# Squares of the query heads: column sums on TensorE replaced by transposes and row sums on ScalarE

## Chip, core and metric

The kernel runs on one core of one Trainium2 chip. The metric is the time of one execution in microseconds (us). In this text PE is TensorE (PEld its weight loads), ACT is ScalarE, DVE is VectorE, POOL is GpSimd and SP is SyncE, which issues DMA. The program runs two layers of an encoder trunk over 768 tokens (a prompt of 512 and a sample of 256), and the change touches a stretch of about 180 us in the second layer.

## What is computed

Everything is float32. Only the mixer of the second layer matters here: queries and keys of each head are divided by the root of their mean square over the 128 features of the head, turned by rotary angles, and used in softmax attention. Eight query heads share two key heads.

```
def rms_norm(x, gain):
    y = xf * lax.rsqrt(jnp.mean(xf * xf, axis=-1, keepdims=True) + NORM_EPS)
    return (y * gain.astype(jnp.float32)).astype(x.dtype)

def c_mixer(x, norm_g, w_in, qn_g, kn_g, w_out):
    h = rms_norm(x, norm_g)
    q, k, v = jnp.split(h @ w_in, [ATTN_HEADS * HEAD_DIM, (ATTN_HEADS + KV_HEADS) * HEAD_DIM], axis=-1)
    q = rms_norm(q.reshape(b_, s_, ATTN_HEADS, HEAD_DIM), qn_g)
    k = rms_norm(k.reshape(b_, s_, KV_HEADS, HEAD_DIM), kn_g)
    ...
    q = apply_axial_rope(q, ang_row, ang_col)
    k = apply_axial_rope(k, ang_row, ang_col)
    ...
        sc = jnp.einsum('bqkgd,bskd->bkgqs', qblk, k).astype(jnp.float32) * scale
        pr = jax.nn.softmax(sc, axis=-1).astype(v.dtype)
        return jnp.einsum('bkgqs,bskd->bqkgd', pr, v)
    ...
    return x + o @ w_out
```

## The kernel before

**Layout.** Activations stand with the 128 features of a tile on the partitions and the 768 tokens along the free dimension. A projection is cut into units: one unit gives 128 output features for all tokens. Each operand is split into a high and a low part, so one product is three matmuls (`product3`, L574 to L576), and a unit is 8 feature tiles times 2 halves of 384 tokens times 3 matmuls = 48 matmuls. The high part of a weight is copied by ACT (L1127), the low part is a subtraction on DVE (L1491).

**The stretch of the heads.** `C_UNITS` lists 15 units: two keys, two values, eight queries (q0 to q7) and three early units of the output projection ("o"), which are shorter because they use only 5 or 6 of the 8 tiles. Each unit is cut into 8 slots of 6 matmuls (3 or 6 in an "o" unit). After each slot PE runs what the table `PLAN` holds for that slot: `between(slot)`. ACT and DVE walk through the same slots with their own parts of the same entries, each strictly in order. Engines meet only through semaphores, so a wait of one instruction holds everything behind it on its engine.

**A head.** The unit of head i ends with slot 8(n+1)-1, n being its place in `C_UNITS`; below, "step s" of head i is slot 8(n+1)+s. At step 0 DVE writes the second half of the head from PSUM into `T[2 + i % 2]` (L1948), and ACT squares the whole tile into `T[1]` (L1399, `head_evacuate`). At step 2 PE sums the squares over the features: six matmuls with a 128x128 block of squares as the stationary operand and a column of ones as the moving one (L1009, `head_sums`), into bank 3 of `misc_ps`. Then ACT takes the root (L1408, `head_root`) and DVE the reciprocal `q_scale` (L1958). The scale is applied within the softmax: DVE multiplies the row maximum by it (L1982) and ACT uses it in the exponential (L1427).

**What else stands in the same steps.** Attention of a head runs one unit and more behind its projection. The six score steps r = 0 to 5 of head i-2 stand in steps -5 to 0 of head i (that is how the slots fall: 8(n+1)+11+r of their own head). Probabilities are transposed by PE (L1032, `flip`) and copied by ACT into `probs_t` or `sample_t` (L1436, `flipped`) three slots later, so flip r=3 stands in step 1 of head i, r=4 in step 2 and r=5 in step 3; the large product with the values (L1042) stands in step 3 too. Head 0 and head 1 have no attention of earlier heads beside them. ACT's exponential and its root use different function tables, and the program holds an `ACT_TABLE_LOAD` at each change between them.

Of the kernel before, what the change touches and what calls it, by code (L numbers as in the profile page):

```python
# [222 lines left out]
for _i, (_n, _kind, _j) in enumerate(QK):  # L223
    _at = 8 * (_n + 1)
    if _kind == "q":
        for _r in range(HEAD_STEPS):
            _put(_at + 11 + _r, "scores", _j * HEAD_STEPS + _r)
        for _r in range(HEAD_STEPS):
            _put(_at + 12 + _r, "softmax", _j * HEAD_STEPS + _r)
    _put(_at + 2, "sums", _i)  # L230
    if _kind == "k":
        _put(_at + 5, "broadcast", _i)
    _put(_at + (6 if _kind == "k" else 4), "turn", _i)
    _put(_at + 8, "split", _i)
# [20 lines left out]
def trunk_kernel(nc, x_prompt, x_sample, ab_w_in, ab_w_out, c_w_in, c_w_out, w_gate, w_up, w_down,  # L255
                 columns, up_pad, tables, rope, dft, y_prompt, y_sample):
    ctx = ExitStack()
    with ctx:
# [36 lines left out]
        expsum = at("expsum", [2, 2], fresh(32))  # L295
        assert place[0] <= nc.sbuf_usable_end, (place[0], nc.sbuf_usable_end)
# [132 lines left out]
        silu_done, prod_done, act_hi, act_lo = sem("silu_done"), sem("prod_done"), sem("act_hi"), sem("act_lo")  # L429
        qk_sq, turn_landed, turn_scaled, rope_gained = sem("qk_sq"), sem("turn_landed"), sem("turn_scaled"), sem("rope_gained")  # L430
# [140 lines left out]
        def _(pe):  # L571
# [432 lines left out]
            def head_sums(i):  # L1004
                pe.wait_ge(qk_sq, i + 1)
                bank = 3 if QK[i][1] == "q" else 0
                pe.wait_ge(root_done, CHAIN["qk"] + i)
                for m in range(TT):
                    last = pe.matmul(misc_ps[:, bank, 2 * m:2 * m + 2], T[1][:, m * P:(m + 1) * P], ones[:, :],  # L1009
                                     start=True, stop=True)  # L1010
                last.then_inc(colsum_done, 1)

# [33 lines left out]
            def between(slot):  # L1046
                for what, i in PLAN.get(slot, ()):
                    if what == "sums":
                        head_sums(i)
                    elif what == "broadcast":  # L1050
# [56 lines left out]
        def _(act):  # L1107
# [293 lines left out]
            def head_root(i):  # L1401
# [4 lines left out]
                if QK[i][1] == "q":  # L1406

                    act.activation(root[:, g % 2, :], misc_ps[:, 3, 0:2 * TT:2], ACT.Sqrt,  # L1408
                                   bias=cols[:, COL["eps_sum"]:COL["eps_sum"] + 1]).then_inc(root_done, 1)
                else:  # L1410
                    act.activation(root[:, g % 2, :], misc_ps[:, 0, 0:2 * TT:2], ACT.Sqrt, scale=1.0 / HD,
                                   bias=cols[:, COL["eps"]:COL["eps"] + 1]).then_inc(root_done, 1)
# [40 lines left out]
            for slot in range(SLOTS):  # L1453
# [6 lines left out]
                if slot % 8 == 0 and j in UNIT_OF:  # L1460
                    act.wait_ge(unit_read, reads(BASE["c"] + j))
                    head_evacuate(UNIT_OF.index(j), BASE["c"] + j)
                for what, i in PLAN.get(slot, ()):
                    if what == "sums":
                        head_root(i)
                    elif what == "split":
# [15 lines left out]
        def _(dve):  # L1482
# [450 lines left out]
            def evacuate_half(j, half):  # L1933
# [8 lines left out]
                else:  # L1942
                    i = UNIT_OF.index(j)
                    if i >= 2:
                        dve.wait_ge(qk_sq, i - 1)
# [54 lines left out]
            for slot in range(SLOTS):  # L2000
# [5 lines left out]
                for what, i in PLAN.get(slot, ()):  # L2006
                    if what == "sums":
# [151 lines left out]
```

## Time and profile before

| what | value |
|---|---|
| median of 3 runs | 1636.93 us (1633.57 to 1638.05) |
| the profiled execution | 1636.16 us |
| its span in the trace | 1633.3 us |
| PE busy | 1594.1 us, 98% of the span |
| DVE busy / ACT busy | 64% / 41% |
| granted TensorE clock | 0.997 of full speed |

The span is the time from the first to the last instruction; the profiled execution is 2.9 us longer than its span and 0.8 us below the median. The chain of work that ended last is 92% PE. All differences below are made against the profiled execution. Matmuls overlap, so the start of one to the start of the next tells what it costs, not its duration.

### The profile page before, as it was taken

The numbers are of one execution on the slowest core, as the hardware profiler recorded it, in microseconds if no ns is written. First come the engines' busy times: TensorE is split into PE (matmuls) and PEld (weight loads), VectorE is DVE, ScalarE is ACT, GpSimd is POOL, SyncE is SP. The second block draws the span as 40 slices with busy tenths as digits, with TensorE's granted clock in tenths as the row PEclk, the third lists the DMA queues.
The fourth block names the chain that finished last, engine by engine and source line by source line (L and its number), as shares of the span: only waits on it lengthen the run. The fifth ranks groups of instructions, "written<-read, shape, count | busy, mean of one in ns | idle before, by whom it ended". The sixth has DMA issues, their size and how long they took to land.

```text
span 1633.3 us, 23688 instructions
## 1 busy us (share of the span) xinstructions
PE 1594.1 (98%) x9384; PEld 1544.4 (95%) x9384; DVE 1046.8 (64%) x1620; ACT 662.2 (41%) x1068; POOL 81.1 (5%) x50
## 2 busy tenths in 40 slices
PE   6999899999999999999999999999999999999998
PEld 5999889989999999999999888798999999999998
DVE  5433665776775587477654666677677747756764
ACT  4532224453343244144332666555424414423431
POOL 3000100000000000000122221000000000000000
PEclk9999999999999999999999999999999999999999
DMA  4122002222222122212223211031231221221222
GB/s 139 52 65 53 26 26 66 60 70 62 69 76 78 58 72 85 71 52 72 84 69 91 56 41 39 12 91 53 65 89 54 84 71 52 72 84 52 78 78 77
DMA packets 197293, 108.11 MB, mean 66 GB/s; under 512 B 5536, under 2 KB 195104, under 8 KB 197184
## 3 DMA queue, kind: packets, MB, share of 16 engines
q1 hardware_dynamic: 195520, 104.61, 22.8%
q8 instruction: 75, 1.23, 0.3%
q0 software_dynamic: 288, 1.57, 0.3%
q10 hardware_dynamic: 1376, 0.42, 0.1%
q14 instruction: 34, 0.28, 0.1%
HBM read 99.51 MB, written 3.15 MB: 63 GB/s over the span
## 4 chain that ended last, share of the span: by engine, by line
PE 92%; DVE 4%; ACT 1%; issue 1%; DMA 1%; ACTq 0%; DVEq 0%
PE unit_ps L574 15%; PE unit_ps L576 14%; PE unit_ps L575 14%; PE unit_ps L875 13%; PE unit_ps L876 13%; PE unit_ps L877 13%; PE unit_ps L1042 2%; PE misc_ps L1009 1%; PE misc_ps L574 1%; PE misc_ps L576 1%; PE misc_ps L575 1%; PE unit_ps L769 1%; DMA w_raw<-in_ab_w_in 1%; DVE w_lo L1491 1%; DVE negmax L1979 1%
## 5 line engine op out<-in xcount | busy, mean ns | idle before, releaser
L875 PE MATMUL unit_ps<-h_pair,w_hi 128*128 128x384 f32 x1232 | 412.9, 335 | 6.8 <-ACT t L1350 4.4
L877 PE MATMUL unit_ps<-h_pair,w_lo 128*128 128x384 f32 x1232 | 411.6, 334 | 0.0
L876 PE MATMUL unit_ps<-h_pair,w_hi 128*128 128x384 f32 x1232 | 411.6, 334 | 0.0
L574 PE MATMUL unit_ps<-pair_b,w_hi 128*128 128x384 f32 x960 | 322.8, 336 | 7.2 <-DVE w_lo L1491 5.0
L576 PE MATMUL unit_ps<-pair_b,w_lo 128*128 128x384 f32 x960 | 320.9, 334 | 0.0
L575 PE MATMUL unit_ps<-pair_b,w_hi 128*128 128x384 f32 x960 | 320.8, 334 | 0.0
L875 PEld LDWEIGHTS unit_ps<-h_pair,w_hi 128*128 128x128 f32 x1232 | 231.2, 188 | 9.5 <-ACT t L1350 5.7
L876 PEld LDWEIGHTS unit_ps<-h_pair,w_hi 128*128 128x128 f32 x1232 | 231.3, 188 | 0.0
L877 PEld LDWEIGHTS unit_ps<-h_pair,w_lo 128*128 128x128 f32 x1232 | 231.2, 188 | 0.0
L574 PEld LDWEIGHTS unit_ps<-pair_b,w_hi 128*128 128x128 f32 x960 | 180.2, 188 | 9.4 <-DVE w_lo L1491 6.3
L1127 ACT ACTIVATE w_hi<-w_raw 128x1024 fp32r<-128x1024 f32 (+3 forms) x83 | 78.7, 948 | 255.3 <-PE unit_ps L576 193.2
L575 PEld LDWEIGHTS unit_ps<-pair_b,w_hi 128*128 128x128 f32 x960 | 180.3, 188 | 0.4
L576 PEld LDWEIGHTS unit_ps<-pair_b,w_lo 128*128 128x128 f32 x960 | 180.2, 188 | 0.0
L1864 DVE TENSOR_TENSOR t<-unit_ps,rstd 128x768 f32<-128x768 f32 x63 | 60.3, 957 | 158.5 <-PE unit_ps L576 158.5
L574 PE MATMUL unit_ps<-pair_a,w_hi 128*128 128x384 f32 x448 | 153.4, 342 | 3.5 <-DVE x L1867 2.0
L576 PE MATMUL unit_ps<-pair_a,w_lo 128*128 128x384 f32 x448 | 150.6, 336 | 0.0
L575 PE MATMUL unit_ps<-pair_a,w_hi 128*128 128x384 f32 x448 | 150.6, 336 | 0.0
L1136 ACT ACTIVATE w_hi<-w_sum 128x512 fp32r<-128x512 f32 x132 | 82.9, 628 | 155.9 <-DVE w_sum L1505 85.3
L1494 DVE TENSOR_TENSOR w_lo<-w_sum,w_hi 128x512 fp32r<-128x512 f32 x132 | 91.0, 689 | 85.0 <-ACT w_hi L1136 85.0
L1491 DVE TENSOR_TENSOR w_lo<-w_raw,w_hi 128x1024 fp32r<-128x1024 f32 (+3 forms) x83 | 97.3, 1173 | 31.5 <-ACT w_hi L1127 29.4
L574 PEld LDWEIGHTS unit_ps<-pair_a,w_hi 128*128 128x128 f32 x448 | 84.8, 189 | 6.3 <-DVE w_lo L1491 2.4
L575 PEld LDWEIGHTS unit_ps<-pair_a,w_hi 128*128 128x128 f32 x448 | 84.8, 189 | 1.1
(255 smaller groups left out, 2045.9 us busy)
## 6 DMA issues: line engine op xcount, KB each, us to landing
w_raw<-in_w_gate SPq DMA_DIRECT2D x22, 512.0 KB, 3.9
w_raw<-in_w_up SPq DMA_DIRECT2D x22, 512.0 KB, 5.2
w_raw_more<-in_w_gate SPq DMA_DIRECT2D x22, 512.0 KB, 3.9
w_raw_more<-in_w_up SPq DMA_DIRECT2D x22, 512.0 KB, 5.2
w_raw<-in_w_down SPq DMA_DIRECT2D x24, 384.0 KB, 3.5
w_raw_more<-in_w_down SPq DMA_DIRECT2D x24, 384.0 KB, 3.5
w_raw<-in_ab_w_in SPq DMA_DIRECT2D x16, 512.0 KB, 4.0
w_raw<-in_c_w_in SPq DMA_DIRECT2D x12, 512.0 KB, 3.9
```

The source lines that it names most:

```text
L574: pe.matmul(out, w_hi, m_hi, start=start, stop=False)
L575: pe.matmul(out, w_hi, m_lo, start=False, stop=False)
L576: return pe.matmul(out, w_lo, m_hi, start=False, stop=stop)
L875: pe.matmul(out, hi, m_hi, start=starts and k == 0, stop=False, skip_group_check=True)
L876: pe.matmul(out, hi, m_lo, start=False, stop=False, skip_group_check=True)
L877: last = pe.matmul(out, lo, m_hi, start=False, stop=k == HK - 1, skip_group_check=True)
L1042: last = pe.matmul(values_bank[:, 0:ln], v_c[:, s0 // P + m, kv * HD:(kv + 1) * HD], probsT[a % 2][:, m, 0:ln], start=m == 0, stop=m == ln ...
L1127: act.activation(unit_hi(n)[:, 0:tiles, 0:used], raws[slot][:, 0:tiles, 0:used], ACT.Copy).then_inc(hi_split, 1)
L1136: act.activation(whi[:, HALF_AT[n], :, :], source, ACT.Copy).then_inc(hi_split, 1)
L1491: dve.tensor_tensor(unit_lo(n)[:, 0:tiles, 0:used], raws[RAW_AT[n][0][0]][:, 0:tiles, 0:used], unit_hi(n)[:, 0:tiles, 0:used].bitcast(F32) ...
L1494: dve.tensor_tensor(wlo[:, HALF_AT[n], :, :], product_source(n), whi[:, HALF_AT[n], :, :].bitcast(F32), ALU.subtract).then_inc(lo_split, 1)
L1864: dve.tensor_tensor(two(T[1][:, :]), down_banks(layer, f), rstd[:, :, :], ALU.mult).then_inc(y_scaled, 1)
```

## The change

For query heads, the square on ACT (L1399) and the column sums on PE (L1009) are gone. In their place PE transposes the head itself, so that tokens are on the partitions: four blocks of 128 tokens (the prompt) at step 1 and two (the sample) at step 2, both into bank 3 of `misc_ps`, the second over the columns of the first. ACT squares each 128x128 block from PSUM and lets the instruction sum its rows (`accum_out`) into the new small tile `q_sums`: four instructions at step 1, two at step 2. PE's second group waits until the first four squares are done (`q_summed`). The root moves to step 9 and the reciprocal to step 10, which are steps 1 and 2 of the next head. Keys stay as they were.

```
-    _put(_at + 2, "sums", _i)
     if _kind == "k":
+        _put(_at + 2, "sums", _i)
         _put(_at + 5, "broadcast", _i)
+    else:
+        _put(_at + 1, "prompt_sums", _i)
+        _put(_at + 2, "sample_sums", _i)
+        _put(_at + 9, "query_root", _i)
+        _put(_at + 10, "query_scale", _i)
...
+            def queries_turned(i, sample):
+
+                pe.wait_ge(unit_read, reads(BASE["c"] + UNIT_OF[i]))
+                if sample or i > KVH:
+                    pe.wait_ge(q_summed, 2 * (i - KVH) + sample)
+                for m in range(SEQ // P, TT) if sample else range(SEQ // P):
+                    at_column = m % (SEQ // P) * P
+                    last = pe.transpose(misc_ps[:, 3, at_column:at_column + P], T[2 + i % 2][:, m * P:(m + 1) * P], ident)
+                last.then_inc(colsum_done if sample else q_turned, 1)
...
+            def query_sums(i, sample):
+
+                g = CHAIN["qk"] + i
+                if sample:
+                    act.wait_ge(colsum_done, g + 1)
+                else:
+                    act.wait_ge(q_turned, i - KVH + 1)
+                    act.wait_ge(colsum_done, CHAIN["qk"] + KVH)
+                for m in range(SEQ // P, TT) if sample else range(SEQ // P):
+                    at_column = m % (SEQ // P) * P
+                    last = act.activation(T[1][:, m * P:(m + 1) * P], misc_ps[:, 3, at_column:at_column + P], ACT.Square,
+                                          accum_out=q_sums[:, i % 2, m:m + 1])
+                last.then_inc(q_summed, 1)
+
+            def query_root(i):
+
+                g = CHAIN["qk"] + i
+                act.wait_ge(inv_done, g - 1)
+                act.wait_ge(q_summed, 2 * (i - KVH + 1))
+                act.activation(root[:, g % 2, :], q_sums[:, i % 2, :], ACT.Sqrt,
+                               bias=cols[:, COL["eps_sum"]:COL["eps_sum"] + 1]).then_inc(root_done, 1)
...
-                if slot % 8 == 0 and j in UNIT_OF:
+                if slot % 8 == 0 and j in UNIT_OF[0:KVH]:
                     act.wait_ge(unit_read, reads(BASE["c"] + j))
                     head_evacuate(UNIT_OF.index(j), BASE["c"] + j)
...
                     i = UNIT_OF.index(j)
                     if i >= 2:
-                        dve.wait_ge(qk_sq, i - 1)
+                        if i - 2 < KVH:
+                            dve.wait_ge(qk_sq, i - 1)
+                        else:
+                            dve.wait_ge(colsum_done, CHAIN["qk"] + i - 1)
```

In the code `i` counts the two keys too, so the text's head 0 is `i == KVH`. The order of instructions on ACT around steps 0 to 3 of a head in the middle (heads 2 to 6), before. L1427 is the exponential of r=5, L1420 the high part of the previous head, L1399 the square, L1408 the root of this head:

```order
L1399 ACTIVATE t_73<-t_75 128x768
L1427 ACTIVATE upw,expsum<-misc_ps,negmax,q_scale 128x256
L1420 ACTIVATE pair_b<-t_76 128x768
L1436 ACTIVATE probs_t<-unit_ps 128x4x128
L1436 ACTIVATE sample_t<-misc_ps 128x2x128
L1408 ACT_TABLE_LOAD
L1408 ACTIVATE root<-misc_ps,cols 128x6
L1127 ACTIVATE w_hi<-w_raw 128x1024
L1436 ACTIVATE sample_t<-unit_ps 128x2x128
```

The same place in the changed kernel, where L1462 is the exponential, L1455 the high part, L1471 the copies of the flips, L1446 the root of the head before, L1437 the new squares and L1145 the weight copy:

```order
L1462 ACTIVATE upw,expsum<-misc_ps,negmax,q_scale 128x256
L1455 ACTIVATE pair_b<-t_77 128x768
L1471 ACTIVATE probs_t<-unit_ps 128x4x128
L1446 ACT_TABLE_LOAD
L1446 ACTIVATE root<-q_sums,cols 128x6
L1437 ACTIVATE t_74,q_sums<-misc_ps 128x128 x4
L1471 ACTIVATE sample_t<-misc_ps 128x2x128
L1437 ACTIVATE t_74,q_sums<-misc_ps 128x128 x2
L1145 ACTIVATE w_hi<-w_raw 128x1024
L1471 ACTIVATE sample_t<-unit_ps 128x2x128
```

The table load and the root now stand ahead of the four squares of the prompt, and the large square is gone. The order on PE at steps 2 and 3 of such a head, before (L1032 flips r=4, L1009 is the column sums, L1042 the product with the values):

```order
L1032 MATMUL misc_ps<-tab,sumsq 128x128 [waits pT_read,s_norm]
L1032 MATMUL misc_ps<-tab,sumsq 128x128
L1009 MATMUL misc_ps<-ones,t_73 128x2 [waits root_done,qk_sq]
L1009 MATMUL misc_ps<-ones,t_73 128x2 x5
L574 MATMUL unit_ps<-pair_a,w_hi 128x384
```

The changed kernel from the flip of step 1 on (L1048 is the flip, L1026 the new transposes, L581 to L583 the products of the slot):

```order
L1048 MATMUL unit_ps<-tab,t_78 128x128 [waits pT_read,s_norm]
L1048 MATMUL unit_ps<-tab,t_78 128x128 x3
L1026 MATMUL misc_ps<-tab,t_75 128x128 [waits q_summed,unit_read]
L1026 MATMUL misc_ps<-tab,t_75 128x128 x3
L581 MATMUL unit_ps<-pair_a,w_hi 128x384
L582 MATMUL unit_ps<-pair_a,w_hi 128x384
L583 MATMUL unit_ps<-pair_a,w_lo 128x384
...
L1048 MATMUL misc_ps<-tab,sumsq 128x128
L1026 MATMUL misc_ps<-tab,t_75 128x128 [waits q_summed,unit_read]
L1026 MATMUL misc_ps<-tab,t_75 128x128
```

Between the two groups of transposes PE has six matmuls of the unit and two flips; the second group waits for ACT's squares of the first.

## Rows read from the trace of the kernel before

**Rows 1.** The page: busy time of PE, and the chain that ended last
```profile
PE 1594.1 (98%) x9384; PEld 1544.4 (95%) x9384; DVE 1046.8 (64%) x1620; ACT 662.2 (41%) x1068; POOL 81.1 (5%) x50
...
PE 92%; DVE 4%; ACT 1%; issue 1%; DMA 1%; ACTq 0%; DVEq 0%
```

**Rows 2.** Windows: stretch, its length, busy of PE, PEld, DVE, ACT, POOL; clock, DMA
```profile
925.00:945.00 20.00, 20.00 (x113) 17.18 (x112) 13.41 (x34) 13.55 (x27) 3.63 (x2) 1.00 0.18 48
```

**Rows 3.** Timeline of PE, head 3, steps 1 to 3: start, duration, line, operation
```profile
934.88 0.60 PE L1032 MATMUL unit_ps<-tab,t 128*128 128x128 f32 x4
935.24 0.42 PE L574 MATMUL unit_ps<-pair_a,w_hi 128*128 128x384 f32 x1
...
936.37 0.38 PE L1032 MATMUL misc_ps<-tab,sumsq 128*128 128x128 f32 x2
936.59 1.40 PE L1009 MATMUL misc_ps<-ones,t 128*128 128x2 f32 x12
937.85 0.42 PE L574 MATMUL unit_ps<-pair_a,w_hi 128*128 128x384 f32 x1
```

**Rows 4.** Timeline of ACT, head 3, steps 0 to 3
```profile
934.15 0.84 ACT L1399 ACTIVATE t<-t 128x768 f32<-128x768 f32 x1
934.88 0.56 ACT L1427 ACTIVATE upw<-misc_ps,negmax,q_scale 128x256 f32<-128x256 f32 x1
935.33 0.20 ACT L1427 ACTIVATION_READ_ACCUMULATOR upw<-misc_ps,negmax,q_scale 128x1 f32 x1
935.42 0.84 ACT L1420 ACTIVATE pair_b<-t 128x768 fp32r<-128x768 f32 x1
936.16 0.59 ACT L1436 ACTIVATE probs_t<-unit_ps 128x512 f32<-128x512 f32 x1
...
937.19 1.28 ACT L1408 ACT_TABLE_LOAD   x1
938.49 0.27 ACT L1408 ACTIVATE root<-misc_ps,cols 128x6 f32<-128x6 f32 x1
938.65 1.05 ACT L1127 ACTIVATE w_hi<-w_raw 128x1024 fp32r<-128x1024 f32 x1
942.83 0.38 ACT L1436 ACTIVATE sample_t<-unit_ps 128x256 f32<-128x256 f32 x1 [3.13 <-PE unit_ps L1032]
```

**Rows 5.** Timeline of DVE, head 3: the maximum for exponential r=5, and the next scores
```profile
934.48 0.21 DVE L1982 TENSOR_SCALAR negmax<-negmax,q_scale 128x1 f32<-128x1 f32 x1
...
943.53 0.69 DVE L1979 TENSOR_REDUCE negmax<-misc_ps 128x1 f32<-128x512 f32 x1 [2.30 <-PE misc_ps L576]
```

**Rows 6.** Groups of ACT's instructions: busy, mean ns of one, idle before
```profile
L1436 ACT ACTIVATE probs_t<-misc_ps 128x512 f32<-128x512 f32 x16 | 9.5, 592 | 0.0
...
L1427 ACT ACTIVATE upw<-misc_ps,negmax,q_scale 128x256 f32<-128x256 f32 x8 | 4.5, 563 | 0.9 <-DVE negmax L1982 0.9
...
L1436 ACT ACTIVATE sample_t<-misc_ps 128x256 f32<-128x256 f32 x8 | 3.1, 387 | 0.2
...
L1123 ACT ACTIVATE turns<-w_raw 128x128 f32<-128x128 f32 x1 | 0.3, 312 | 5.7 <-PE unit_ps L576 5.7
```

**Rows 7.** Timeline of ACT: a copy that PE waits for
```profile
1136.04 0.47 ACT L1350 ACTIVATE t<-unit_ps 128x384 f32<-128x384 f32 x1
```

**Rows 8.** Timeline of PE: the matmul that waited for that copy
```profile
1136.57 0.45 PE L875 MATMUL unit_ps<-h_pair,w_hi 128*128 128x384 f32 x1 [1.13 <-ACT t L1350]
```

**Rows 9.** Timeline of PE, head 0, around the column sums
```profile
890.27 0.33 PE L574 MATMUL unit_ps<-pair_a,w_hi 128*128 128x384 f32 x1
...
891.31 1.40 PE L1009 MATMUL misc_ps<-ones,t 128*128 128x2 f32 x12
892.57 0.42 PE L574 MATMUL unit_ps<-pair_a,w_hi 128*128 128x384 f32 x1
```

**Rows 10.** Timeline of PE, head 7: the first product after the column sums
```profile
1015.63 0.42 PE L574 MATMUL unit_ps<-pair_b,w_hi 128*128 128x384 f32 x1
```

**Rows 11.** Timeline of ACT, head 7, step 1: the copy of flip r=3
```profile
1015.08 0.61 ACT L1436 ACTIVATE probs_t<-unit_ps 128x512 f32<-128x512 f32 x1
```

More of the change, by code:

```diff
@@ L295, in trunk_kernel @@
         expsum = at("expsum", [2, 2], fresh(32))
+        q_sums = at("q_sums", [2, TT], fresh(64))
         assert place[0] <= nc.sbuf_usable_end, (place[0], nc.sbuf_usable_end)
@@ L429, in trunk_kernel @@
         silu_done, prod_done, act_hi, act_lo = sem("silu_done"), sem("prod_done"), sem("act_hi"), sem("act_lo")
+        q_turned, q_summed = sem("q_turned"), sem("q_summed")
         qk_sq, turn_landed, turn_scaled, rope_gained = sem("qk_sq"), sem("turn_landed"), sem("turn_scaled"), sem("rope_gained")
@@ L1005, in head_sums @@
                 pe.wait_ge(qk_sq, i + 1)
-                bank = 3 if QK[i][1] == "q" else 0
                 pe.wait_ge(root_done, CHAIN["qk"] + i)
                 for m in range(TT):
-                    last = pe.matmul(misc_ps[:, bank, 2 * m:2 * m + 2], T[1][:, m * P:(m + 1) * P], ones[:, :],
+                    last = pe.matmul(misc_ps[:, 0, 2 * m:2 * m + 2], T[1][:, m * P:(m + 1) * P], ones[:, :],
                                      start=True, stop=True)
                 last.then_inc(colsum_done, 1)
+            def queries_turned(i, sample):
[6 more added lines that the diff above has]
+                last.then_inc(colsum_done if sample else q_turned, 1)
             def attention_scores(j):
@@ L1049, in between @@
                         head_sums(i)
+                    elif what in ("prompt_sums", "sample_sums"):
+                        queries_turned(i, what == "sample_sums")
                     elif what == "broadcast":
@@ L1405, in head_root @@
                 act.wait_ge(inv_done, g - 1)
-                if QK[i][1] == "q":
-                    act.activation(root[:, g % 2, :], misc_ps[:, 3, 0:2 * TT:2], ACT.Sqrt,
-                                   bias=cols[:, COL["eps_sum"]:COL["eps_sum"] + 1]).then_inc(root_done, 1)
-                else:
-                    act.activation(root[:, g % 2, :], misc_ps[:, 0, 0:2 * TT:2], ACT.Sqrt, scale=1.0 / HD,
-                                   bias=cols[:, COL["eps"]:COL["eps"] + 1]).then_inc(root_done, 1)
+                act.activation(root[:, g % 2, :], misc_ps[:, 0, 0:2 * TT:2], ACT.Sqrt, scale=1.0 / HD,
+                               bias=cols[:, COL["eps"]:COL["eps"] + 1]).then_inc(root_done, 1)
+            def query_sums(i, sample):
+                g = CHAIN["qk"] + i
+                if sample:
+                    act.wait_ge(colsum_done, g + 1)
+                else:
+                    act.wait_ge(q_turned, i - KVH + 1)
[11 more added lines that the diff above has]
+                               bias=cols[:, COL["eps_sum"]:COL["eps_sum"] + 1]).then_inc(root_done, 1)
             def head_hi(i):
@@ L1465, in _ @@
                         head_root(i)
+                    elif what in ("prompt_sums", "sample_sums"):
+                        query_sums(i, what == "sample_sums")
+                    elif what == "query_root":
+                        query_root(i)
                     elif what == "split":
@@ L2006, in _ @@
                 for what, i in PLAN.get(slot, ()):
-                    if what == "sums":
+                    if what in ("sums", "query_scale"):
                         head_inverse(i)
```

## The prediction

> **What bounds the kernel now.** The page comes first: PE is busy for 98% of the span and makes 92% of the chain that ended last [rows 1]. So a microsecond taken from PE is worth a microsecond, and one for which PE must wait costs one. The stretch of the heads is no exception: in the 20 us around head 3 PE is busy for all 20.00, at full clock, with ACT busy for 13.55 and DVE for 13.41 [rows 2]. The averages say that ACT has room. The timelines say where it has it, and that is what decides here. Next to each other, PE and ACT at steps 1 to 3 of head 3 show that ACT is late there: PE has begun flip r=3 at 934.88 [rows 3], ACT copies it from 936.16, by when PE is nearly through the products of step 2, and ACT's table load and root fill its time to 938.65 [rows 4]. Nothing on PE waits for that today. ACT catches up during the long product with the values, where it idles for 3.13 us [rows 4]. DVE is caught up then too, since it waits 2.30 us for PE's next scores [rows 5]. So each head of the middle begins afresh, and a delay within steps 1 and 2 does not grow from head to head.
>
> **PE's own work.** Out go the column sums: 936.59 to 937.85, 1.26 us a head [rows 3]. In come six transposes. The flips are the same form of matmul: four take 934.88 to 935.24, 0.36 us, and two take 936.37 to 936.59, 0.22 us [rows 3], together 0.58. That is 0.68 us less a head, 5.4 us for eight, if PE never waits.
>
> The Trainium skill (TensorE: Matmul & The Clock Gate, Part 4: PE-mode transpose) gives about 275 ns for a 128x128 transpose in a kernel's context, in bf16. Six would then be 1.65 us, more than the sums cost, and PE's own part would be a loss of 0.39 us a head. The trace goes against it: its four flips together take 0.36 us from start to start [rows 3], so one costs 0.09 and the latency overlaps.
>
> **The new wait.** PE's second group of transposes overwrites the columns of the first, so it waits for ACT's four squares. On ACT these stand behind the copy of flip r=3, and, new, behind the table load and the root of the head before. I follow ACT through head 3:
> - The old square (0.84 long, 934.15 to the next start at 934.88) is gone [rows 4]. That helps by little, since exponential r=5 needs DVE's 934.48 + 0.21 = 934.69 [rows 5]. With 0.06 of handing over, taken from the PE matmul that started at 1136.57 after ACT's copy ended at 1136.04 + 0.47 = 1136.51 [rows 7, 8], it starts at 934.75 and not 934.88: 0.13 earlier.
> - The copy of flip r=3 then starts at 936.03 and ends 0.59 later at 936.62 [rows 4]. The table load takes 1.28, with 0.02 on either side, and the root starts at 937.94. The instruction behind it started 0.16 after it (938.49, 938.65) [rows 4], so the squares start at 938.10.
> - A square of 128 elements is in no row. A copy of 256 from PSUM takes 0.387 and one of 512 takes 0.592 [rows 6], so 128 elements take 0.10 off: 0.285. The next start comes 0.11 before the end (934.88 + 0.56 = 935.44 against 935.33), and the read of the accumulator adds 0.09 (935.33 to 935.42) [rows 4]: 0.27 a square. A dearer end is the exponential with its accumulator, 934.88 to 935.42 for 256 elements [rows 4], 0.54, less the same 0.10: 0.44. I take 0.27, because the exponential has scale and bias from memory and the square has neither, and because the one 128x128 copy, from SBUF, took 0.312 and not more [rows 6]. No row gives less, so 0.27 is also the low end.
> - Four squares: the fourth starts at 938.10 + 3 x 0.27 = 938.91, its read ends at + 0.17 + 0.20 = 939.28, and PE starts its two transposes at 939.34. With 0.22 for these, the products of step 3 start at 939.56.
>
> Before, they started at 937.85 [rows 3]: **1.71 us later**. PE arrives at that wait at about 936.59 + 0.36 = 936.95, so it stands idle for some 2.4 us, and the 0.68 saved is inside this. Heads 2 to 6 have these neighbours: 5 x 1.71 = 8.6 us.
>
> **Head 7** lies in an "o" unit. PE arrives earlier and ACT does not: its copy of flip r=3 started at 1015.08 [rows 11]. Less 0.13, plus 0.61 for the copy, 0.02 + 1.28 + 0.02 for the load, 0.16 for the root, 1.18 for the squares, 0.06 and 0.22, the products start at 1018.48, against 1015.63 [rows 10]: 2.9 us later.
>
> **Heads 0 and 1** have no load ahead of the squares (head 1's predecessor's root is done before, without a change of table). Step 1 of head 0 ends at 890.27 [rows 9]. The last of four transposes ends 0.60 later [rows 3], the squares take 0.06 + 1.18, PE resumes at 0.06, and two transposes take 0.22: 892.39, against 892.57 [rows 9]. That is 0.2 us earlier each, -0.4 for both, though PE idles here too: the slot's 1.04 us (890.27 to 891.31) cannot cover 1.18.
>
> **What else moves.** Two more table loads come on ACT, for the root of head 0 is no longer ahead of all exponentials alone: head 1's root now follows head 0's exponentials, and head 7's follows head 6's. Head 1's load is the one counted at head 2. Head 7's stands in step 1 of the next "o" unit and an exponential's load follows it in step 3. Nothing on PE waits for it at once; I price it at 0.3, between 0 and one load, 1.3, because ACT idles 3.13 us at the like place of a middle head [rows 4]. The two squares of the sample and the later weight copy stand behind PE's resume, about 0.7 us of extra work on ACT, and are covered by the same 3.13. The low part on DVE shifts with them and is covered by its 2.30 [rows 5]. The reciprocal waits for a root that comes about 0.5 us earlier than before (937.94 against 938.49), so the scores' scale is never late. SP's loads and POOL's rotary products get more time, not less.
>
> **Sum.** 8.6 + 2.9 - 0.4 + 0.3 = 11.4 us. On the profiled execution, 1636.16 us, that gives 1647.6; on the median, 1636.93, 1648.3. Forecast **1648 us**, 0.7% slower.
>
> **The rivals.**
> - *Dear squares.* With 0.44 for each, four cost 0.68 more at every head, the two first ones too: 8 x 0.68 = 5.4, so 1653.5. For it speaks the only accumulating row; against it the pointers that a square lacks. Chance 0.17, with all cases in between that end nearer to it.
> - *A dear switch of tables.* The change puts the switch between the copy and what PE waits for. If a switch held ACT for as long again as its load, six heads would lose 1.28 more, 7.7 us: 1656. Against it: in the row the load starts at 937.19 and the root at 938.49, with nothing beside the load [rows 4]. Chance 0.03. The Trainium skill (ScalarE: Activation LUTs, What ACT_TABLE_LOAD costs) is this rival's source: it adds about 1.38 us of drain to a load of 1.283. By it the six heads lose 8.3 us more; the trace agrees on the load and shows no drain.
> - *ACT is in time* (no change). If the load and root, 1.48 us from the copy's end to the squares' start, were over by the time the flip arrives, all heads would be like head 0: 8 x -0.2 = -1.6, about 1635. That needs ACT to reach the load before PE's flip r=3, but in program order it stands behind that copy. Chance 0.10, mostly for some slack that I misread.
> - *No wait at all* (faster). PE keeps its 5.4 us: 1631.5. It decides at the arrival: the fourth square must be read by 936.95, and in my account it is 939.28, so ACT would have to be 2.3 us earlier. If the change did not do what it says, with the squares read sooner or the groups in different columns, it would be this one; the printed order shows the wait in place. Chance 0.05.
>
> **How the numbers follow.** The forecast's own case has 0.65. Low end: 0.3 us less at each of six heads, 1646, and 2 us for the scatter of runs; high end: the dear squares and the scatter. Range 1643 to 1655, which leaves out no more than 0.2. A measurement of this kernel tells about 0.3%, 4.9 us, from no change. Slower by more than that, above 1641.8: 0.65 + 0.17 + 0.03 = 0.85. Within: 0.10. Faster, below 1632: 0.05.
>
> **What would show it.** In the changed kernel's timeline of PE, the second transposes (L1026) of heads 2 to 6 should stand behind an idle time of about 2.4 us that an ACT square (L1437) ends, of about 3.5 for head 7 (PE arrives there some 0.5 us earlier, since its slot has 3 products and not 6) and of 0.5 for heads 0 and 1; the sum of these waits should be near 16 us. The square should take 0.28 us, and the stretch should hold two table loads more. The time from one head to the next should grow by about 1.7 us in the middle. No wait of PE at the scores or the values should be new. I am wrong if the wait is there but the stretch is not longer, if PE does not wait, or if the time is lost at another line.

## The result, and the profile after

| | median us | runs | range of the runs |
|---|---|---|---|
| before | 1635.25 | 4 | 1633.49 to 1638.05 |
| changed | 1654.21 | 4 | 1653.77 to 1656.57 |

The changed kernel takes 1.0115 of the time before, 95% interval 1.0100 to 1.0129: slower by 1.15%, or 19.0 us between the medians. The profiled execution took 1654.00 us, against 1636.16. The forecast was 1648, 11.4 us more than before; the direction is right, and of the size some 6 us are missing.

The page of the changed kernel, busy time and the chain that ended last:

```profile
PE 1597.7 (97%) x9336; PEld 1543.4 (93%) x9336; DVE 1044.5 (63%) x1620; ACT 672.7 (41%) x1158; POOL 81.0 (5%) x50
...
PE 90%; DVE 5%; ACT 3%; issue 2%; DMA 1%; ACTq 0%; DVEq 0%
```

PE makes 48 matmuls fewer than in [rows 1] and is nevertheless busy 3.6 us longer. The shorter part of the chain that PE makes (90%, before 92%) and the longer one of ACT (3%, before 1%) are the new waits. The longer busy time can't be a wait, and not the new work either: six transposes are cheaper than the sums. It is the part that the forecast lacked.

The list of PE's waits over the whole changed kernel (engine, line, who ended it; us in total, times, longest) begins with the new one:

```profile
PE misc_ps L1026 <- ACT t L1437: 15.3, 8, 3.7
```

Eight waits, 15.3 us together, at the place and by the engine named in the forecast.

Head 3 on PE, steps 1 to 3 and the product with the values behind them; it answers to [rows 3]:

```profile
939.24 0.60 PE L1048 MATMUL unit_ps<-tab,t 128*128 128x128 f32 x4
939.68 0.60 PE L1026 MATMUL misc_ps<-tab,t 128*128 128x128 f32 x4
940.03 0.42 PE L581 MATMUL unit_ps<-pair_a,w_hi 128*128 128x384 f32 x1
...
941.16 0.38 PE L1048 MATMUL misc_ps<-tab,sumsq 128*128 128x128 f32 x2
943.74 0.41 PE L1026 MATMUL misc_ps<-tab,t 128*128 128x128 f32 x2 [2.20 <-ACT t L1437]
943.91 0.42 PE L581 MATMUL unit_ps<-pair_a,w_hi 128*128 128x384 f32 x1
...
945.11 5.21 PE L1058 MATMUL unit_ps<-probs_t,v_c 128*128 128x512 f32 x8
950.16 0.38 PE L1048 MATMUL unit_ps<-tab,upw 128*128 128x128 f32 x2
```

And the same head on ACT, from the copy of flip r=3 on; it answers to [rows 4]:

```profile
940.38 0.58 ACT L1471 ACTIVATE probs_t<-unit_ps 128x512 f32<-128x512 f32 x1
940.98 1.28 ACT L1446 ACT_TABLE_LOAD   x1
942.27 0.30 ACT L1446 ACTIVATE root<-q_sums,cols 128x6 f32<-128x6 f32 x1
942.48 0.26 ACT L1437 ACTIVATE t<-misc_ps 128x128 f32<-128x128 f32 x1
942.63 0.19 ACT L1437 ACTIVATION_READ_ACCUMULATOR t<-misc_ps 128x1 f32 x1
942.73 0.27 ACT L1437 ACTIVATE t<-misc_ps 128x128 f32<-128x128 f32 x1
...
943.38 0.22 ACT L1437 ACTIVATION_READ_ACCUMULATOR t<-misc_ps 128x1 f32 x1
...
944.19 0.28 ACT L1437 ACTIVATE t<-misc_ps 128x128 f32<-128x128 f32 x1 [0.32 <-PE misc_ps L1026]
```

Count from flip r=3 (939.24) and the forecast's steps are there one by one: copy at +1.14 (forecast 1.15), root at +3.03 (3.06), first square at +3.24 (3.22), PE goes on at +4.50 (4.46), the products of step 3 at +4.67 (4.68). In [rows 3] these stood at 937.85 - 934.88 = +2.97. So the wait itself makes this head 1.70 us longer; 1.71 was forecast.

But the head does not end there. The product with the values takes 5.21 us. Before, the same eight matmuls took 3.60, as a row of the timeline of PE before shows, with the flip that follows:

```profile
938.98 3.60 PE L1042 MATMUL unit_ps<-probs_t,v_c 128*128 128x512 f32 x8
942.41 0.38 PE L1032 MATMUL unit_ps<-tab,upw 128*128 128x128 f32 x2
```

From the products of step 3 to that flip it was 942.41 - 937.85 = 4.56 us and is now 950.16 - 943.91 = 6.25: 1.69 us more, with PE busy all the time. Two windows of the changed kernel show the cause (stretch, its length, busy of PE, PEld, DVE, ACT, POOL; granted clock, DMA share, GB/s):

```profile
945.00:955.00 10.00, 10.00 (x36) 6.59 (x35) 4.84 (x10) 4.57 (x9) 0.00 (x0) 0.83 0.18 53
965.00:985.00 20.00, 18.11 (x98) 15.40 (x99) 12.86 (x32) 12.87 (x37) 2.32 (x2) 1.00 0.10 27
```

In the 10 us behind head 3's wait the granted clock averages 0.83. Of two levels, 2.4 and 1.2 GHz, that is a third of the stretch at the lower one: (1 - 0.83) x 10 / 0.5 = 3.4 us at half speed, which costs 1.7. The second window holds head 4, whose wait is as long, and there the clock stays at 1.00:

```profile
966.89 0.41 PE L1026 MATMUL misc_ps<-tab,t 128*128 128x128 f32 x2 [2.21 <-ACT t L1437]
...
968.19 3.60 PE L1058 MATMUL unit_ps<-probs_t,v_c 128*128 128x512 f32 x8
```

The budget of the stretch of the heads is then as below, from the starts of the same instructions in both traces. "By the clock" is what is added from step 3's first product of a head to flip r=5 behind it. "By the wait" is what is added ahead of that product, counted from flip r=5 of the head before; heads 0 to 2 have no such flip ahead, so heads 1 and 2 are counted from step 3's first product of the head before, and head 0 from the end of its step 1.

| heads | longer by the wait, us | by the clock, us |
|---|---|---|
| 0, 1 | -0.21, -0.19 | 0, 0 |
| 2 | 1.88 | 1.64 |
| 3 | 1.70 | 1.69 |
| 4 | 1.71 | 0 |
| 5 | 1.70 | 1.69 |
| 6 | 1.71 | 0 |
| 7 | 2.80 | 1.66 |
| sum | 11.1 | 6.7 |

Behind head 7 nothing more is lost. Together 17.8 us. What is left of the 18.9 us between the spans (1652.2 and 1633.3) lies ahead of the heads, where the changed kernel is 1.2 us late (891.51 against 890.27 at the same point), where the clock fell at other waits in one execution than in the other, and where the change touches nothing. That part scatters: in the ten traces of this document one and the same product ahead of the heads starts anywhere between 835.60 and 840.74 us. A difference of a few microseconds between two whole traces is therefore no evidence, and the rows of the stretch are.

### The profile page after: what moved, and what is told of

Same layout as the page of the kernel before. It is cut to its first block, busy times and chain, and to the rows that moved or that the text cites. A ratio compares the mean times of both kernels' runs of the same rounds, so it can differ in the third digit from the quotient of the medians.

```text
span 1652.2 us, 23689 instructions
## 1 busy us (share of the span) xinstructions
PE 1597.7 (97%) x9336; PEld 1543.4 (93%) x9336; DVE 1044.5 (63%) x1620; ACT 672.7 (41%) x1158; POOL 81.0 (5%) x50
## 4 chain that ended last, share of the span: by engine, by line
PE 90%; DVE 5%; ACT 3%; issue 2%; DMA 1%; ACTq 0%; DVEq 0%
PE unit_ps L581 14%; PE unit_ps L583 14%; PE unit_ps L582 14%; PE unit_ps L882 13%; PE unit_ps L884 13%; PE unit_ps L883 12%; PE unit_ps L1058 2%; DVE negmax L2021 1%; PE unit_ps L776 1%; PE misc_ps L581 1%; PE misc_ps L583 1%; PE misc_ps L582 1%; PE misc_ps L748 1%; ACT t L1437 1%; DMA w_raw<-in_ab_w_in 1%
## 5 line engine op out<-in xcount | busy, mean ns | idle before, releaser
L581 PE MATMUL unit_ps<-pair_b,w_hi 128*128 128x384 f32 x960 | 322.9, 336 | 7.2 <-DVE w_lo L1530 5.1
L583 PE MATMUL unit_ps<-pair_b,w_lo 128*128 128x384 f32 x960 | 321.1, 334 | 0.0
L581 PEld LDWEIGHTS unit_ps<-pair_b,w_hi 128*128 128x128 f32 x960 | 180.2, 188 | 9.5 <-DVE w_lo L1530 6.3
L1145 ACT ACTIVATE w_hi<-w_raw 128x1024 fp32r<-128x1024 f32 (+3 forms) x83 | 78.7, 948 | 256.5 <-PE unit_ps L583 194.8
L583 PEld LDWEIGHTS unit_ps<-pair_b,w_lo 128*128 128x128 f32 x960 | 180.3, 188 | 0.0
L581 PE MATMUL unit_ps<-pair_a,w_hi 128*128 128x384 f32 x448 | 153.8, 343 | 3.5 <-DVE x L1906 2.0
L583 PE MATMUL unit_ps<-pair_a,w_lo 128*128 128x384 f32 x448 | 151.5, 338 | 0.0
L581 PEld LDWEIGHTS unit_ps<-pair_a,w_hi 128*128 128x128 f32 x448 | 84.9, 190 | 6.4 <-DVE w_lo L1530 2.4
```

The costliest lines, as they stand in the source:

```text
L581: pe.matmul(out, w_hi, m_hi, start=start, stop=False)
L583: return pe.matmul(out, w_lo, m_hi, start=False, stop=stop)
L1145: act.activation(unit_hi(n)[:, 0:tiles, 0:used], raws[slot][:, 0:tiles, 0:used], ACT.Copy).then_inc(hi_split, 1)
```

## The experiments

All expectations stood before the runs. "Theory" in them is the account above: PE's wait for ACT's four squares, plus, as far as it is named, the clock behind it. Times are medians, each ratio is to the runs of the kernel before on the same chip.

### The second transposes one step later

```diff
-        _put(_at + 2, "sample_sums", _i)
+        _put(_at + 3, "sample_sums", _i)
```

> The two transposes and two squares of the sample move from step 2 to step 3 of their head, on PE behind the 3.4 us product with the values and the scores r=0, on ACT behind exponential r=0. Nothing else changes: six transposes, six squares, the load and the root ahead of the squares stay. Theory (the loss of the change is PE's wait for the first four squares, plus the clock that falls after that wait): the squares end about 939.3 in the terms of head 3, PE comes to its second group after 943, so no wait and no fall of the clock in the stretch; PE keeps its 0.68 us at each of eight heads, -5.4 us against the kernel before, about 1630 (ratio 0.997). Rival (the transposes themselves lower the granted clock, or ACT's extra instructions delay the scores): the granted clock falls in this run too, or new waits stand at the scores, and the time stays above the kernel before.

1630.20 us (5 runs, 1628.19 to 1630.66), ratio 0.9958, interval 0.9946 to 0.9969. The second group now stands behind the product with the values, and the wait is gone altogether. The list of PE's waits in the stretch of the heads (885 to 1090 us) no longer has a line for the squares; it begins with a wait for a weight's low part:

```profile
PE unit_ps L581 <- DVE w_lo L1530: 1.8, 2, 1.5
```

PE at heads 3 and 4, the products with the values:

```profile
934.76 3.60 PE L1058 MATMUL unit_ps<-probs_t,v_c 128*128 128x512 f32 x8
953.86 3.60 PE L1058 MATMUL unit_ps<-probs_t,v_c 128*128 128x512 f32 x8
```

One head takes 953.86 - 934.76 = 19.10 us, against 958.73 - 938.98 = 19.75 before: 0.65 less, where the prediction had 0.68 "if PE never waits". All of the loss is one step of the plan. With it the change is a gain, by the medians 24 us faster than as it was made; the rows give 11.1 of waits, 6.7 of clock and 8 x 0.65 = 5.2 of PE's own work, 23.0 in all. This is the version to keep.

### The root one step later

```diff
-        _put(_at + 9, "query_root", _i)
+        _put(_at + 10, "query_root", _i)
```

> The root moves by one step, so that it and its table load stand behind the four squares of the next head's prompt and not ahead of them. Theory: the squares come 1.5 us earlier, PE's wait falls from 2.2 us to about 0.8 at heads 2 to 6 and from 3.7 to 2.2 at head 7; products of step 3 come 0.2 us later than in the kernel before at five heads, 1.3 at head 7, 0.2 earlier at two: +2 us with the load in the tail. If the clock falls only after waits of 2 us and more, it stays up at heads 2 to 6, and the total is +2 to +4 us, about 1638. Rival (any wait of PE here lets the clock fall, 1.7 us a time): +2 + 4 x 1.7 = +9 us. Rival (the load does not matter, the squares alone are dear): no change from 1654.

1637.71 us (12 runs, 1634.66 to 1642.02), ratio 1.0012, interval 1.0002 to 1.0023. Table load and root now stand behind the squares. PE's waits for the squares, in the same stretch, and the longest of them at head 7:

```profile
PE misc_ps L1026 <- ACT t L1437: 5.6, 8, 2.0
```

```profile
1015.18 0.41 PE L1026 MATMUL misc_ps<-tab,t 128*128 128x128 f32 x2 [2.05 <-ACT t L1437]
1016.48 3.60 PE L1058 MATMUL unit_ps<-probs_t,v_c 128*128 128x512 f32 x8
```

The waits of heads 2 to 6 fell to about 0.6 us (0.57 to 0.64), which is what the 0.68 saved on PE's own work pays for, so the kernel is nearly back where it began: by the budget above it is some 1.5 us longer over the eight heads, 1.2 of them at head 7, and the ratio says 2.0. The load and the root ahead of the squares, 2.20 - 0.60 = 1.6 us of each wait, are what made it a loss, with the clock behind the longer waits. In this trace the clock stayed at 1.00, behind 2.05 us too.

### No table load: the root left out

```diff
-                act.activation(root[:, g % 2, :], q_sums[:, i % 2, :], ACT.Sqrt,
+                act.activation(root[:, g % 2, :], q_sums[:, i % 2, :], ACT.Square,
```

> The root of the query heads is left out: a square stands in its place, which needs no other function table, so both table loads of a head go and the order stays. The queries' scale is wrong by that. Theory: 1.30 us less ahead of the squares at six heads, PE's wait falls to 0.9 us at heads 2 to 6 and to 2.4 at head 7, +3 us against the kernel before, without a fall of the clock at heads 2 to 6: about 1638 to 1640. Rival (a switch of tables costs its load again as a drain): it would give back 2.6 us at six heads, faster than the kernel before.

This kernel leaves out the root, so the scale of its queries is wrong; only its time is of use. 1640.51 us (6 runs, 1638.03 to 1643.54), ratio 1.0024, interval 1.0013 to 1.0035. ACT at head 3:

```profile
937.44 0.58 ACT L1471 ACTIVATE probs_t<-unit_ps 128x512 f32<-128x512 f32 x1
937.92 0.29 ACT L1446 ACTIVATE root<-q_sums,cols 128x6 f32<-128x6 f32 x1
938.11 0.27 ACT L1437 ACTIVATE t<-misc_ps 128x128 f32<-128x128 f32 x1
```

From the copy's start to the first square it is 0.67 us and was 942.48 - 940.38 = 2.10: without the load 1.43 come back, of which 1.28 is the load and 0.15 the pieces on either side of it. PE's waits in heads 2 to 6 are 0.76 to 0.83 long, 1.4 shorter. So the rival of the dear switch falls: the Trainium skill (ScalarE: Activation LUTs, What ACT_TABLE_LOAD costs) adds some 1.38 us of drain to a load, and by that 2.7 would have come back. The clock stayed up in heads 2 to 6. At head 7, where the wait is longer, it fell:

```profile
1019.46 0.41 PE L1026 MATMUL misc_ps<-tab,t 128*128 128x128 f32 x2 [2.23 <-ACT t L1437]
...
1020.93 5.09 PE L1058 MATMUL unit_ps<-probs_t,v_c 128*128 128x512 f32 x8
```

### A wait of that length in the kernel before, without transposes

This is the kernel before, and it keeps its column sums; the squares of the query heads move behind the copy of flip r=3, with a small root ahead of them that brings the table load there.

```diff
...
-                if slot % 8 == 0 and j in UNIT_OF:
+                if slot % 8 == 0 and j in UNIT_OF[0:KVH]:
+                    act.wait_ge(unit_read, reads(BASE["c"] + j))
+                    head_evacuate(UNIT_OF.index(j), BASE["c"] + j)
+                if slot % 8 == 1 and j in UNIT_OF[KVH:]:
+                    act.activation(spare[:, :], ones[:, :], ACT.Sqrt)
                     act.wait_ge(unit_read, reads(BASE["c"] + j))
```

> The kernel before, with column sums and without any transpose of heads, but the square of a query head is put at step 1 behind the copy of flip r=3 and behind a small root of ones that forces the table load there (the real root then needs none). PE so waits for ACT at the same place, about 2.4 us at heads 2 to 6 and 3.6 at head 7. Theory (the idle time lets the clock fall, whatever PE does after it): +5 x 2.4 + 3.6 = +15.6 us, and on top falls of the clock at some or all of the six heads, 1.7 us each, four of them giving +22, about 1657. Rival (the clock falls because of the transposes or of their writing into the bank): the granted clock stays at 1.00 in the stretch, +15.6, about 1651.

1663.67 us (4 runs, 1660.59 to 1667.71), ratio 1.0167, interval 1.0151 to 1.0182. PE waits 2.15 to 2.19 us in heads 2 to 6 and 3.26 at head 7. Heads 3 and 4:

```profile
944.24 1.50 PE L1010 MATMUL misc_ps<-ones,t 128*128 128x2 f32 x12 [2.15 <-ACT t L1400]
...
947.34 4.62 PE L1043 MATMUL unit_ps<-probs_t,v_c 128*128 128x512 f32 x8
968.07 1.50 PE L1010 MATMUL misc_ps<-ones,t 128*128 128x2 f32 x12 [2.16 <-ACT t L1400]
...
971.11 4.68 PE L1043 MATMUL unit_ps<-probs_t,v_c 128*128 128x512 f32 x8
```

The clock fell at all six waits, where the sum in the expectation took four, and a head takes 968.07 - 944.24 = 23.83 us, 4.1 more than before: 2.4 by the wait and 1.65 by the clock. So a fall needs neither the new transposes nor the squares' accumulators; it also follows where PE waits in the kernel before. The stretch behind the wait is not the same, though. Here PE goes on with 1.4 us of matmuls of two moving columns, in the changed kernel with 0.2 us of transposes. That all five waits of 2.15 to 2.19 were followed by a fall here, and only three of five of 2.20 to 2.24 there, may be owed to this; no run tests it.

### The old sums with the root in its new place

```diff
     _put(_at + 2, "sums", _i)
+    if _kind == "q":
+        _put(_at + 9, "query_root", _i)
+        _put(_at + 10, "query_scale", _i)
...
```

(ACT and DVE take the root and the reciprocal of a query head at these two entries, no longer at "sums".)

> The other half of the change alone: column sums and the square stay as in the kernel before, and only the root and the reciprocal of a query head move to steps 9 and 10. The column sums of the next head must wait for that root, since both use the same bank. Theory: ACT's load and root end 1.6 us after the copy of flip r=3, so PE waits 1.8 us at heads 2 to 6 and 2.9 at head 7, and +5 x 1.8 + 2.9 + 0.3 = +12 us is lost to waiting, with nothing won on PE; clock falls of 1.7 us each come at head 7 and perhaps at some of the others, +12 to +22 us, about 1648 to 1658. Rival (moving the root is harmless and the loss belongs to the small squares): no wait, no change from the kernel before.

1658.75 us (4 runs, 1656.65 to 1660.07), ratio 1.0129, interval 1.0111 to 1.0146. The column sums are written over those of the head before, so PE must wait for the root that reads these:

```profile
PE misc_ps L1012 <- ACT root L1411: 11.6, 6, 2.9
```

The waits are 1.80, four times 1.72, and 2.88 us. The clock fell behind five of the six; these are heads 5 and 6, as long in their waits, one with a fall and one without:

```profile
988.47 1.47 PE L1012 MATMUL misc_ps<-ones,t 128*128 128x2 f32 x12 [1.72 <-ACT root L1411]
990.93 5.29 PE L1045 MATMUL unit_ps<-probs_t,v_c 128*128 128x512 f32 x8
1011.89 1.47 PE L1012 MATMUL misc_ps<-ones,t 128*128 128x2 f32 x12 [1.72 <-ACT root L1411]
1014.37 3.60 PE L1045 MATMUL unit_ps<-probs_t,v_c 128*128 128x512 f32 x8
```

So the place of the root alone costs as much as the whole change: by the budget above 12.6 us by the waits and 8.3 by the clock. The wait is another one, for the root itself and not for squares behind it, and the time on ACT ahead of it is the same copy and table load. Together with the run with the root one step later, where transposes and row sums stayed and the loss was gone, this says that they are not what is dear in the change.

### The four squares twice

```diff
...
+                if not sample:
+                    for m in range(SEQ // P):
+                        last = act.activation(T[1][:, m * P:(m + 1) * P], misc_ps[:, 3, m * P:(m + 1) * P], ACT.Square,
+                                              accum_out=q_sums[:, i % 2, m:m + 1])
+                    last.then_inc(q_again, 1)
+                    act.wait_ge(q_again, i - KVH + 1)
```

> The changed kernel with the four squares of the prompt done twice, the second time behind a semaphore of the first. Theory: four more squares at 0.25 us and one handing over, 1.2 us more of waiting at each of eight heads (+9 us on the changed kernel for the wait alone), and the clock now falls at all six heads from 2 to 7, since the wait is 3.4 us and more, in place of four of them: +9 + 2 x 1.7 = +13, about 1667. Rival (what costs is the switch of tables or the transposes, the squares are hidden): no change from 1654. Rival (the falls come by chance, whatever the length of the wait): some of the six heads keep full clock.

1665.14 us (4 runs, 1660.81 to 1667.39), ratio 1.0174, interval 1.0153 to 1.0194. Each wait grew by 1.1 to 1.2 us, that is four squares at 0.25 and the step between the two rows of squares: 1.45 and 1.44 in heads 0 and 1, 3.37 to 3.40 in heads 2 to 6, 4.83 at head 7. Together the eight grew by 9.4 us. The stretch of the heads is 11.6 us longer than in the changed kernel (head 0's first transposes to flip r=5 of head 7: 1046.02 - 886.74 = 159.28 against 1039.23 - 891.51 = 147.72), so the clock takes 2.2 more and not the 3.4 of two full falls. The median lies 10.9 and 12.7 us above the two of the changed kernel, so the squares' time reaches the end of the kernel. Behind the first two waits the clock stayed, behind the six others it fell, at head 3 and the later ones sooner than in the changed kernel. PE at head 3, and its transposes at head 4:

```profile
943.69 0.51 PE L1026 MATMUL misc_ps<-tab,t 128*128 128x128 f32 x2 [3.38 <-ACT t L1443]
943.85 0.67 PE L581 MATMUL unit_ps<-pair_a,w_hi 128*128 128x384 f32 x1
944.32 0.52 PE L582 MATMUL unit_ps<-pair_a,w_hi 128*128 128x384 f32 x1
944.64 0.52 PE L583 MATMUL unit_ps<-pair_a,w_lo 128*128 128x384 f32 x1
...
967.94 0.66 PE L1026 MATMUL misc_ps<-tab,t 128*128 128x128 f32 x2 [3.37 <-ACT t L1443]
```

The first product is followed by the second after 0.47 us and the second by the third after 0.32, where at full clock it is 0.26 and 0.17. At heads 4 to 7 the two transposes already take 0.66 us and not 0.41, so there the clock was down when PE went on. These four falls cost 1.2 to 1.4 us from the first product to flip r=5, against 1.62 and 1.65 at heads 3 and 2: a part of the slow time passed while PE still stood (ahead of head 7's transposes, from 1035 to 1040, the granted clock averages 0.94).

### The changed kernel once more

> The changed kernel again, on the chip of these runs. Theory: six of its waits are of 2.2 us or more; the waits are the same to 0.1 us, 15.3 us in sum, while the number of heads at which the clock falls may differ from the four of six seen before, 1.7 us for each: between 1647 (none) and 1658 (all). Rival (the heads at which it falls are fixed by the program): again heads 2, 3, 5 and 7 and no other.

1652.46 us (4 runs, 1649.21 to 1654.42), ratio 1.0090, interval 1.0070 to 1.0110. Its trace has falls at the same heads as the first one, 2, 3, 5 and 7 (products with the values of 4.37, 5.09, 4.87 and 4.75 us, at heads 4 and 6 of 3.60), behind waits of 2.17 to 2.24 and 3.66. Two traces of one program that agree speak for some regularity in which waits are followed by a fall, but for no more. The traced execution was the slowest of these four; the fastest took 1649.21 us at a mean granted clock of 0.995, against 0.991, so it had fewer falls somewhere, and no trace says where. And one wait is the same in all ten traces: 2.04 us for DVE some 50 us ahead of head 0, in code that no run changes. It is followed by a fall in three of them (before, spare transposes, old sums with the root in its new place) and not in the seven others. So a fall is not settled by the length of the wait and the instructions around it.

### Spare transposes in the time of the wait

The changed kernel, with transposes that nobody reads on PE ahead of its wait, in columns 384 to 512 of a bank whose products use 0 to 384. ACT's work and its place stay.

```diff
+                if sample and i >= KVH + 2:
+                    for _ in range(34 if i == KVH + 7 else 20):
+                        pe.transpose(unit_ps[:, 0, 1, HALF:HALF + P], T[2 + i % 2][:, 0:P], ident)
                 if sample or i > KVH:
                     pe.wait_ge(q_summed, 2 * (i - KVH) + sample)
```

> The changed kernel, with spare transposes on PE ahead of its wait for the squares: 20 in heads 2 to 6 (about 0.09 us each, so 1.9 us of a wait of 2.2) and 34 in head 7 (3.1 of 3.66). They write columns that nobody reads; no other engine's work changes, and ACT's squares end when they did. Theory (the waits cost 11.1 us, and what comes on top is the granted clock that falls after PE has stood still): the waits shrink to 0.2 to 0.6 us, the products behind them start when they did in the changed kernel, head to head about 21.5 us, all values products at 3.60 us, no slice of the stretch below a granted clock of 1.00, and a profiled run near 1654.0 - 6.7 = 1647.3, against 1654.0; median 1647, that is 1.006 to 1.008 of before. Rival (the clock falls for another reason, such as the transposes or this place in the program): four to six long values products as before, 1652 to 1655. If the spare transposes are dearer than 0.09 us, PE comes late to the squares and the time is above 1647 by 20 times the excess a head, with no wait left: that would show in the waits.

1645.49 us (5 runs, 1643.95 to 1646.63), ratio 1.0059, interval 1.0045 to 1.0072. PE at head 3:

```profile
934.37 0.60 PE L1051 MATMUL unit_ps<-tab,t 128*128 128x128 f32 x4
...
936.54 2.35 PE L1024 MATMUL unit_ps<-tab,t 128*128 128x128 f32 x20
938.79 0.44 PE L1029 MATMUL misc_ps<-tab,t 128*128 128x128 f32 x2
938.98 0.42 PE L581 MATMUL unit_ps<-pair_a,w_hi 128*128 128x384 f32 x1
...
940.13 3.60 PE L1061 MATMUL unit_ps<-probs_t,v_c 128*128 128x512 f32 x8
```

The 20 transposes took 2.25 us and filled the wait to its end; they cost 0.11 each and not 0.09. The products of step 3 start 938.98 - 934.37 = 4.61 us behind flip r=3, in the changed kernel 4.67. So the delay through ACT is there but for 0.06 us, and PE does nothing useful in it. Yet all products with the values take 3.60 again, and the stretch stays at full clock, as in the window of this head:

```profile
925.00:945.00 20.00, 20.00 (x118) 17.21 (x117) 11.45 (x30) 12.92 (x37) 3.65 (x2) 1.00 0.17 45
```

From head 0's second transposes to flip r=5 of head 7 it is 1029.11 - 890.24 = 138.87 us, in the changed kernel 1039.23 - 893.43 = 145.80: 6.9 us, which are the 6.7 of the budget, within 0.2. The medians differ by 8.7 us from the changed kernel's first runs and by 7.0 from its second ones. This kernel takes about the time that was forecast for the change, because it is the change without the fall of the clock.

## Why the prediction was right, and what was mis-sized

- **What bounds.** Right. PE's idle time and PE's own work decide: taking the wait away turned 1.0115 into 0.9958.
- **PE's own work, 0.68 less a head.** 0.65 by the version with no wait. One transpose of the four takes 0.09 (939.68 to 940.03 for four). The rule of the Trainium skill that was weighed there (TensorE: Matmul & The Clock Gate, Part 4: PE-mode transpose), about 275 ns each, would have made a head longer. The trace has such a duration for one (0.27 us, median of the 32 flips into `misc_ps`), but the next starts long before its end.
- **The new wait.** Right in place, cause and length. PE goes on 4.50 us behind flip r=3, forecast 4.46. The profile counts 2.20 us idle, not 2.4, since it counts from the end of the last transpose of flip r=4 and the forecast from where the next could have started. Sum 15.3, forecast near 16.
- **The square.** 0.25 us from one to the next (942.48, 942.73), at the low end that was taken, 0.27. The root, now read from SBUF, took 0.30 and the next instruction started 0.21 after it, not 0.16. The two errors cancel. The rival of dear squares (0.44) falls. Its 1653.5 is close to the result, but by another cause: the time of 1654 alone could not have told them apart, the rows do. That the time lies inside the range given, 1643 to 1655, is luck in this sense: the room at its upper end was made for dear squares, and the clock filled it. One more fall of 1.7 us would have left it. (The range's own ends add up to 1644 and 1655.5.)
- **Heads 2 to 6, 5 x 1.71 = 8.6.** Measured 1.88 + 1.70 + 1.71 + 1.70 + 1.71 = 8.7. **Head 7, 2.9:** 2.80 (its terms add up to 1018.50 and not 1018.48, which changes nothing). **Heads 0 and 1, -0.4:** -0.40. **Tail, 0.3:** nothing. The two more loads came (15 in the place of 13) and were hidden. Sum of the waits' part 11.1 us, forecast 11.4.
- **What failed** is the step that had no term: that PE goes on behind the wait as fast as before. The forecast read full clock in [rows 2], a stretch in which PE never stood still, and took it over into one in which it stands still for 2 us in every head. Measured, four of the six waits of 2.2 us and more cost another 1.64 to 1.69 us each, 6.7 in all, as PE ran for about 3.4 us at 1.2 GHz. The spare transposes took these 6.7 us away and left the delay. By the prediction's own signs this part of it is wrong: it is time lost at another line, the products with the values (L1058), and from head 3 to head 4 the growth is 967.06 - 943.91 - 19.75 = 3.4 us and not 1.7. The sign "no new wait at the scores" held but for one of 0.2 us, between heads 1 and 2.
- **A row that would have warned** was in the trace before. A wait of PE of nearly this length, ahead of the heads, has products behind it 0.32 us apart:

```profile
837.63 0.69 PE L574 MATMUL unit_ps<-pair_a,w_hi 128*128 128x384 f32 x1 [2.04 <-DVE x L1867]
838.12 0.53 PE L575 MATMUL unit_ps<-pair_a,w_hi 128*128 128x384 f32 x1
838.44 0.53 PE L576 MATMUL unit_ps<-pair_a,w_lo 128*128 128x384 f32 x1
```

  The granted clock averages 0.84 there over 11 us. In the changed kernel's trace the same place had no fall (1.00, the first product 0.44 long), so from this row the price would have been a chance: between 0 and 6 x 1.7 = 10 us on top, and a forecast of 1648 to 1658 where 1648 was given.
- **The other rivals.** ACT in time, and no wait at all: neither happened; PE waited at all eight heads.

## What to carry to other kernels

A wait on an engine that bounds a kernel is to be priced with what the engine does behind it: here two microseconds of standing still cost TensorE 1.7 more through its clock at some heads and nothing at others, and filling the wait with useless transposes was faster than waiting. Where a step hands work to another engine and needs it back, look at what stands in that engine's queue ahead of it (a table load and a root here) and at which large piece of one's own work can go in between: a move by one step was worth 24 us, the work itself 5. And where two causes give the same time, as dear squares and the clock did here, only rows tell which it was.

## What the runs showed of the hardware

- **The clock behind a wait.** The granted clock fell to 1.2 GHz for about 3.4 us (0.83 on average over 10 us) after some waits of PE and not after others. Over all traces taken, at the waits for squares and roots in the stretch of the heads: no fall behind 20 waits of 0.25 to 0.83 us nor behind two of 1.45; a fall behind four of five of 1.72 to 1.80; none behind the one of 2.05; behind 12 of 16 between 2.15 and 2.24; and behind all 10 of 2.88 us and more. The five of 1.72 to 1.80, and five of the 12, have column sums behind them and not transposes, so they don't compare with the others by length alone. Elsewhere in the same traces: none behind the ten waits of 1.51 to 1.53 us for a weight's low part behind the heads, and behind three of the ten of 2.04 us ahead of them.
- **What decides it** stays open. Heads 3 and 4 of the changed kernel, and the wait of 2.04 us in ten traces, have equal waits with and without a fall. No run changed one wait's place in time and nothing else.
- **Work in place of the wait** kept the clock at 1.00: 20 spare transposes at each of five heads and 34 at one, 0.11 us each, where four of the six had a fall without them.
- **A fall is late or at once.** The first slow product came 0.3 us after PE had gone on at head 2 of the changed kernel and some 1 us after it at heads 3, 5 and 7, the last behind 3.66 us of waiting. Behind 3.4 us (the squares twice) it was 0.5 at head 2 and the first product at head 3, and from head 4 on the clock was down already; ahead of the heads it was the first product behind 2.04 us. So this doesn't go by the length of the wait either. The cost was the same within 0.05 us in the changed kernel's four falls, 1.64 to 1.69; where the fall came before PE went on, it was 1.2 to 1.4 from the first product on.
- **Small sums along rows by ScalarE** are cheap: 128 columns from PSUM squared and accumulated in 0.27 us, read of the accumulator 0.20, next start 0.25 after the last.
- **A change of tables** cost its load of 1.28 us and about 0.15 around it, with no drain, and removing it gave back that much.
